# The forget bias of the attention logits as one product of three stacked fp32r parts, and the split of half of the attention output moved into the last gate group

## The chip, the cores and the metric

The kernel runs on one core of one Trainium2 chip. The metric is the device time of one execution, in microseconds (us), lower is better; what is compared are medians of several runs.

## The reference

One block of a hybrid encoder on 256 tokens of width 2048, in float32. The part that matters here is the forgetting attention with 8 heads of 128:

```python
log_fa = log_sigmoid(ff + fox_f_bias)          # (1, 256, 8)
c      = cumsum(log_fa, axis=1)
logits = where(mask, q_t . k_s / sqrt(128) + c_t - c_s, -inf)
ya     = (softmax(logits) @ v).reshape(1, 256, 1024) @ w_a_up
x      = x + (sigmoid(ga) * ya + sigmoid(gb) * yb) @ w_o
```

`yb` is a gated linear recurrence that is computed beside it; after this block come a product-key expert layer and a last norm. The term `- c_s` is the forget bias: it is the same for all queries of a head and depends on the key's position alone.

## The kernel before

Five engines have their own instruction lists, which semaphores tie together. Large products are made from parts: a weight tile of 128 x 2048 (`raw`, 1 MB, loaded by the SP queue) is rounded by ACT to `w_hi` (`hi`, L604 to L613, two halves of a unit), DVE subtracts to get `w_lo` (`lo`, L955 to L961), and TensorE adds three fp32r products (hi by hi, lo by hi, hi by lo). One such tile is a *unit*, and four units, or two for the narrow matrices, make a *group* of 512 output columns. `raw`, `w_hi` and `w_lo` have two buffers each: the load of unit u waits until `lo` of unit u-2 is done, `hi` of unit u until TensorE is done with unit u-2.

The groups follow in a fixed order, written out by hand on every engine: G_HQF, G_HIG, G_FQK, G_FV (queries, keys, values), G_GA (four gate groups, in which the attention runs), G_AUP (four groups that multiply the attention's output by `w_a_up`), G_GB, G_WO, G_WQ.

The attention is done in four pairs of heads. On TensorE `logits(pair)` (L1837 to L1848) makes four products of queries and keys (L1845) and, into the same sum, four bias products (L1846): the 8 rows `neg_c`, picked by one column of the identity that is read as 128 equal columns. Both are plain fp32, for which the trace has two records each. In the gate group n TensorE does units 0 and 1, `weighted_v(n-1)` (L1866, L1868), unit 2, unit 3, `transpose_p(n)` (L1856) and `logits(n+1)`; in the last group `transpose_p(3)` comes before unit 3 and `weighted_v(3)` behind it. DVE adds the rest of the bias and the mask (L1209), ACT takes the exponential (L697), DVE normalizes and copies the result of each pair (`copy_ya`, L1236). `neg_c` itself is made in the second value group: scan (L1172), then times -1 (L1173), which also reports `c_ready`.

The attention's output is split in two halves of four heads each: `hi_ya` on ACT (L718) and `lo_ya` on DVE (L1246), which reports `ya_split`. In the kernel before both `hi_ya(0)` and `lo_ya(0)` stand after the last gate group, `lo_ya(0)` behind `copy_ya(3)`. Each unit m of a G_AUP group waits for `ya_split` of m+1:

```python
            weighted_v(3)
            loop_two(G_AUP, natural_unit, (ya_hi, ya_lo), ya_split)
```

The loads of `keys_sb` on the POOL queue wait for `ya_split` 2 (L525).

Of the kernel before, what the change touches and what calls it, by code (L numbers as in the profile page):

```python
# [11 lines left out]
P = 128  # L12
S = 256
# [3 lines left out]
H = 8  # L17
# [12 lines left out]
COL_GB = COL_GA + D  # L30

G_HQF, G_HIG, G_FQK, G_FV, G_GA, G_AUP, G_GB, G_WO, G_WQ, G_END = 0, 4, 8, 12, 14, 18, 22, 30, 34, 38
UK = 4
HK = UK // 2

# [147 lines left out]
class Chain:  # L183
# [5 lines left out]
    def link(self, instruction):  # L189
        self.n += 1  # L190
        instruction.then_inc(self.sem, 1)
        self.engine.wait_ge(self.sem, self.n + self.turn)
# [10 lines left out]
def build(nc, x, norm1_g, w_in, fox_f_bias, hg_lb_logits, hg_norm_g, w_a_up, w_b_up, w_o, norm2_g,  # L203
          peer_wq, peer_keys, peer_u, v_gather, v_dense, norm_f_g, out):
    fp32, u32, f32r = mybir.dt.float32, mybir.dt.uint32, mybir.dt.float32r
    ALU, ACT, AX = mybir.AluOpType, mybir.ActivationFunctionType, mybir.AxisListType
# [13 lines left out]
    with ctx:  # L220
        def sb(name, shape, dt=fp32):
            return ctx.enter_context(nc.sbuf_tensor(name, shape, dt))

        def sem(name):
            return ctx.enter_context(nc.semaphore(name))


        ident = sb("ident", [P, P])
        fox_mask = sb("fox_mask", [P, S])
# [2 lines left out]
        wff = sb("wff", [P, KD, H])  # L232
        wff_hi, wff_lo = sb("wff_hi", [P, KD, H], f32r), sb("wff_lo", [P, KD, H], f32r)
        ff_bias = sb("ff_bias", [H, 1])
        c_tok = sb("c_tok", [P, NT, H])
        lb = sb("lb", [P, 4, H])
        stat = sb("stat", [P, 6, 16])
        fstat = sb("fstat", [P, 3, 16])
# [8 lines left out]
        def at(name, kib, shape, dt=fp32):  # L247
            return nc.alloc_sbuf_tensor_at(name, [P, *shape], dt, offset=arena_at + int(kib * 1024))
# [16 lines left out]
        ya_hi = at("ya_hi", 128, [H, S], f32r)  # L265
# [20 lines left out]
        ff_room = at("ff_room", 200, [2 * KB])  # L286
# [49 lines left out]
        yaT = A2[:, 0:2 * HW].rearrange("p (h s) -> p h s", h=H)  # L336
        keys_sb = A2[:, 0:2 * HW].rearrange("p (u d) -> p u d", d=P)

        ff = T2[0:H, 0:4 * S].rearrange("p (n s) -> p n s", s=S)
        neg_c = ff_room[0:H, 0:S]  # L340
        iota_p = ff_room[:, S:S + P]

        acc = ctx.enter_context(nc.psum_tensor("acc", [P, 2, 2 * GW], fp32))
# [27 lines left out]
        diff_ready, decay_ready, level_ready = sem("diff_ready"), sem("decay_ready"), sem("level_ready")  # L371
        wff_hi_ready, wff_ready = sem("wff_hi_ready"), sem("wff_ready")
        ff_in, ff_abs, ff_exp = sem("ff_in"), sem("ff_abs"), sem("ff_exp")
        ff_log, c_ready, attn_ready, q_scaled = sem("ff_log"), sem("c_ready"), sem("attn_ready"), sem("q_scaled")
        fv_ready, gain_free, hg_gain_in = sem("fv_ready"), sem("gain_free"), sem("hg_gain_in")
        o_ready, ob_ready, ob_hi_ready, ob_split = sem("o_ready"), sem("ob_ready"), sem("ob_hi_ready"), sem("ob_split")
        logit_ready, exp_ready, p_ready = sem("logit_ready"), sem("exp_ready"), sem("p_ready")
        pT_ready, ya_in, ya_hi_ready, ya_split = sem("pT_ready"), sem("ya_in"), sem("ya_hi_ready"), sem("ya_split")
# [222 lines left out]
        def _(act):  # L601
            a = nc.scalar

            def hi(g, m, i=0, per=0):  # L604


                u = UNIT0[g] + m
                act.wait_ge(raw_landed[m % 2], (u // 2 + 1) * 16 + i * per * 8)
                for h in range(2):
                    if u >= 2 or per:  # L610
                        act.wait_ge(unit_done, 2 * (u - 2) + h + 1 + i * per * 2)
                    k = slice(h * HK, (h + 1) * HK)
                    a.activation(w_hi[:, m % 2, k, :], raw[:, m % 2, k, :], ACT.Copy).then_inc(hi_ready, 1)  # L613
# [86 lines left out]
            def gate_a(n):  # L700
# [3 lines left out]
                act.wait_ge(ga_ready, n + 1)  # L704
                act.sem_inc(acc_free[n % 2], 1)

            for n in range(4):
                hi(G_GA + n, 0)
                hi(G_GA + n, 1)
                exps(n)  # L710
                if n:
                    gate_a(n - 1)
                hi(G_GA + n, 2)
                hi(G_GA + n, 3)

            def hi_ya(n):
                act.wait_ge(ya_in, n + 1)
                a.activation(ya_hi[:, 4 * n:4 * n + 4, :], yaT[:, 4 * n:4 * n + 4, :], ACT.Copy).then_inc(ya_hi_ready, 1)  # L718

            hi_ya(0)  # L720
            hi(G_AUP, 0)
            hi_ya(1)
            hi(G_AUP, 1)
            gate_a(3)
# [220 lines left out]
        def _(dve):  # L945
            v = nc.vector
            steps = Chain(dve, dve_step)
            link = steps.link
# [6 lines left out]
            def lo(g, m):  # L955

                for h in range(2):
                    dve.wait_ge(hi_ready, 2 * (UNIT0[g] + m) + h + 1)
                    k = slice(h * HK, (h + 1) * HK)
                    v.tensor_tensor(w_lo[:, m % 2, k, :], raw[:, m % 2, k, :], w_hi[:, m % 2, k, :].bitcast(fp32),  # L960
                                    ALU.subtract).then_inc(lo_ready, 1)  # L961
# [17 lines left out]
            def lo_h(n, second=False):  # L979
# [16 lines left out]
                                        op0=ALU.mult, op1=ALU.mult, accum_out=stat[:, 0, 0:1]))  # L996
# [79 lines left out]
            for h in range(H):  # L1076
                last = v.tensor_scalar(f[:, h * S:(h + 1) * S], k_hg[:, h * S:(h + 1) * S], lb[:, 1, h:h + 1],
                                       lb[:, 0, h:h + 1], ALU.mult, ALU.add)
# [55 lines left out]
            lo(g + 3, 3)  # L1134

            dve.wait_ge(consts_ready, 2)
            for n in range(4):
                g = G_FQK + n
                lo(g, 0)
                if n:  # L1140
                    place(2 * n - 1)
                lo(g, 1)
                if n == 0:
                    hig(3)
                    copied(G_HIG + 3)
                    dve.sem_inc(hgate_in, 1)
                else:
                    fqk(n - 1)
                times(2 * n)
                lo(g, 2)  # L1150
                lo(g, 3)
                place(2 * n)
                times(2 * n + 1)
# [16 lines left out]
                                        op0=ALU.min, op1=ALU.subtract))  # L1170
            link(v.memset(ff[:, 0, :], 1.0))
            link(v.tensor_tensor_scan(ff[:, 1, :], ff[:, 0, :], ff[:, 2, :], 0.0, ALU.mult, ALU.add))  # L1172
            v.tensor_scalar(neg_c, ff[:, 1, :], -1.0, None, ALU.mult).then_inc(c_ready, 1)  # L1173
            lo(G_FV + 1, 0)
            place(LEVELS)
            dve.wait_ge(scr_free[0], use_number("diagonala"))
# [57 lines left out]
            def copy_ya(pair):  # L1234
                half = scratch(f"pv{pair}")
                v.tensor_copy(yaT[:, 2 * pair:2 * pair + 2, :],  # L1236
                              scr[:, half, :].rearrange("p (b s) -> p b s", b=2)[:, :, 0:S]
                              ).then_inc(scr_free[half], 1)
                if pair % 2:
                    dve.wait_ge(scr_free[half], use_number(f"pv{pair}"))  # L1240
                    dve.sem_inc(ya_in, 1)

            def lo_ya(n):
                dve.wait_ge(ya_hi_ready, n + 1)
                k = slice(4 * n, 4 * n + 4)
                v.tensor_tensor(ya_lo[:, k, :], yaT[:, k, :], ya_hi[:, k, :].bitcast(fp32),  # L1246
                                ALU.subtract).then_inc(ya_split, 1)

            for n in range(4):
                g = G_GA + n  # L1250
                lo(g, 0)
                if n == 0:
                    copy_group(G_FV + 1, fv[:, :, GW:2 * GW])
                    copied(G_FV + 1)
                    dve.sem_inc(fv_ready, 1)
                lo(g, 1)
                shift(n)
                if n == 0:
                    copy_o(0)
                else:  # L1260
                    copy_pT(n - 1)
                lo(g, 2)
                normalize(n)
                if n == 3:
                    copy_ya(2)
                lo(g, 3)
                if n in (1, 2):
                    copy_ya(n - 1)
            copy_pT(3)
            lo(G_AUP, 0)  # L1270
            copy_ya(3)
            lo_ya(0)
            lo_ya(1)
            lo(G_AUP, 1)

# [395 lines left out]
            for n in range(2):  # L1671
                cols = slice(n * DW // 2, (n + 1) * DW // 2)
                v.scalar_tensor_tensor(out=y_dense[:, 1, cols], in0=y[1][:, cols], scalar=stat[:, 3, 1:2],
                                       in1=gain_f[:, YHALF[n]], op0=ALU.mult, op1=ALU.mult).then_inc(y_ready, 1)
# [3 lines left out]
        def _(pe):  # L1678
            t_ = nc.tensor
# [121 lines left out]
            to = scr[0:H, half, 0:S]  # L1801
            for k in range(KD):
                t_.matmul(to, wff_hi[:, k, :], hT_hi[:, k, :], start=k == 0, stop=False)
                t_.matmul(to, wff_lo[:, k, :], hT_hi[:, k, :], start=False, stop=False)
                last = t_.matmul(to, wff_hi[:, k, :], hT_lo[:, k, :], start=False, stop=k == KD - 1)
# [12 lines left out]
            for t in range(NT):  # L1818
                last = t_.transpose(scr[:, half, t * H:(t + 1) * H], ff[:, 1, t * P:(t + 1) * P], ident[0:H, 0:H])
# [17 lines left out]
            def logits(pair):  # L1837

                half = enter(f"qk{pair}")
                for b in range(2):  # L1840
                    h = 2 * pair + b
                    for t in range(NT):
                        at0, width = b * GW + (0, P)[t], (t + 1) * P
                        to = scr[:, half, at0:at0 + width]
                        t_.matmul(to, fqT[:, h, t * P:(t + 1) * P], fkT[:, h, 0:width], start=True, stop=False)  # L1845
                        last = t_.matmul(to, ident[0:H, h:h + 1].to_broadcast([H, P]), neg_c[:, 0:width],  # L1846
                                         start=False, stop=True)
                done(f"qk{pair}", last)  # L1848

# [20 lines left out]
                done(f"pv{pair}", last)  # L1870

            pe.wait_ge(q_scaled, 1)
            logits(0)
            hg_output(0)

# [60 lines left out]
            for g in range(G_WO + 1, G_WQ):  # L1936
                for m in range(4):
                    natural_unit(g, m, hT)
                    if m == 2:
                        n = g - G_WO - 1  # L1940
# [127 lines left out]
```

## Time and profile before

| | us |
|---|---|
| median of 3 runs | 2040.73 (2038.14 to 2041.2) |
| profiled execution | 2036.46 |
| its span, first to last instruction | 2034.7 |
| TensorE busy | 1430.0 (70%) |
| DVE busy | 1630.8 (80%) |

Section 2 of the profile page cuts the span into 40 slices of 50.9 us; each digit is the busy share in tenths. The gate groups fall in slices 8 to 10. The chain of waits lists the work that ended last in order of time: a row's duration there is the time until the next step of the chain, not the time in which the instruction was under way.

### The profile page before, as it was taken

How to read it: one execution, taken by the hardware profiler on the slowest of the kernel's cores; microseconds unless marked ns; L12 is line 12 of the kernel's file. 1: busy time of each engine (PE TensorE's matmuls, PEld its weight loads, DVE VectorE, ACT ScalarE, POOL GpSimd, SP SyncE). 2: the span in 40 equal slices, each digit the busy share in tenths (PEclk: the TensorE clock that was granted, in tenths of full speed). 3: DMA queues.
4: the chain of work that ended last, by engine and by line, in shares of the span. 5: the costliest groups of instructions: out<-in, count | busy, mean ns of one | idle time of the engine just before them, and what ended most of it. 6: DMA issues, size and time to landing. Idle time of an engine off the chain costs nothing.

```text
span 2034.7 us, 22867 instructions
## 1 busy us (share of the span) xinstructions
PE 1430.0 (70%) x7933; PEld 1246.2 (61%) x7933; DVE 1630.8 (80%) x2131; ACT 890.4 (44%) x1266; POOL 989.8 (49%) x699
## 2 busy tenths in 40 slices
PE   6999999999999999910000002222359999999997
PEld 6988998877888889900000001211247888888886
DVE  6466775555755556889999999977989999999998
ACT  4354443344443445211111226567756444444444
POOL 1001220000000000177888888888888768888882
PEclk9999999999999999965555555555569999999999
DMA  6556434544565554799999999999955999999996
GB/s 220 179 184 202 149 126 144 173 145 158 176 205 188 199 189 154 273 398 404 420 417 412 421 405 422 415 413 422 420 230 202 393 383 390 390 406 401 385 389 231
DMA packets 145661, 601.83 MB, mean 296 GB/s; under 512 B 14720, under 2 KB 14736, under 8 KB 110096
## 3 DMA queue, kind: packets, MB, share of 16 engines
q0 software_dynamic: 58048, 364.41, 44.2%
q1 hardware_dynamic: 87504, 236.02, 33.1%
q8 instruction: 61, 1.00, 0.2%
q14 instruction: 48, 0.39, 0.1%
HBM read 598.29 MB, written 2.10 MB: 295 GB/s over the span
## 4 chain that ended last, share of the span: by engine, by line
PE 57%; DVE 14%; issue 13%; POOL 7%; DMA 6%; ACT 1%; DVEq 0%; POOLq 0%; SPq 0%; ACTq 0%
PE acc L1727 8%; PE acc L1728 7%; PE acc L1729 7%; POOL slots L542 6%; DVE slots L1479 6%; PE acc L1708 4%; PE acc L1711 4%; PE acc L1710 4%; PE acc L2034 3%; PE scr L2035 3%; DMA slots<-in_peer_u,expert 3%; PE acc L2035 3%; PE scr L2034 3%; PE scr L2036 3%; PE acc L2036 3%
## 5 line engine op out<-in xcount | busy, mean ns | idle before, releaser
L960 DVE TENSOR_TENSOR w_lo<-raw,w_hi 128x1024 fp32r<-128x1024 f32 x272 | 337.9, 1264 | 221.3 <-ACT w_hi L613 217.9
L1479 DVE SCALAR_TENSOR_TENSOR slots<-slots,acc 128x2048 f32<-128x2048 f32 x188 | 424.6, 2285 | 43.0 <-DMA slots<-in_peer_u,expert 40.8
L613 ACT ACTIVATE w_hi<-raw 128x1024 fp32r<-128x1024 f32 x272 | 282.8, 1056 | 373.4 <-PE acc L1729 188.6
L565 POOL DMA_INDIRECT starts<-in_v_gather,expert x256 | 365.9, 1429 | 92.3 <-DVE X L1629 71.6
L542 POOL DMA_INDIRECT slots<-in_peer_u,expert x256 | 248.6, 971 | 241.3 <-DVE expert L1451 145.5
L550 POOL TENSOR_TENSOR slots<-slots,N 128x2048 f32<-128x2048 f32 x62 | 280.6, 4525 | 35.4 <-DMA slots<-in_peer_u,expert 35.2
L894 ACT ACTIVATE v_hi<-v_raw 128x1344 fp32r<-128x1344 f32 x128 | 170.5, 1332 | 261.4 <-PE scr L2036 185.8
L807 ACT ACTIVATE slots<-slots 128x2048 f32<-128x2048 f32 x62 | 118.4, 1910 | 339.9 <-POOL slots L550 339.9
L1991 PE MATMUL scr<-hot_a,hot_b 128*128 128x128 f32 x448 | 92.4, 372 | 220.5 <-DVE hot_b L1524 158.1
L1629 DVE SCALAR_TENSOR_TENSOR X<-starts,weight,X 128x704 f32<-128x704 f32 x256 | 242.0, 945 | 1.0 <-DMA starts<-in_v_gather,expert 0.7
L1727 PE MATMUL acc<-w_hi,hT_hi 128*128 128x512 f32 x576 | 226.5, 393 | 0.8 <-DVE w_lo L960 0.8
L1728 PE MATMUL acc<-w_lo,hT_hi 128*128 128x512 f32 x576 | 224.9, 391 | 0.0
L1729 PE MATMUL acc<-w_hi,hT_lo 128*128 128x512 f32 x576 | 224.9, 390 | 0.0
L1991 PEld LDWEIGHTS scr<-hot_a,hot_b 128*128 128x128 f32 x448 | 80.4, 270 | 233.9 <-issue 212.3
L1646 DVE TENSOR_TENSOR v_lo<-v_raw,v_hi 128x1344 fp32r<-128x1344 f32 x128 | 199.2, 1556 | 10.3 <-issue 8.1
L1708 PE MATMUL acc<-hT_hi,w_hi 128*128 128x256 f32 x512 | 145.7, 285 | 0.7 <-DVE hT_lo L985 0.7
L1711 PE MATMUL acc<-hT_hi,w_lo 128*128 128x256 f32 x512 | 144.9, 283 | 0.0
L1710 PE MATMUL acc<-hT_lo,w_hi 128*128 128x256 f32 x512 | 144.9, 283 | 0.0
L2034 PE MATMUL acc<-v_hi,e_hi 128*128 128x512 f32 (+1 forms) x384 | 141.3, 368 | 4.4 <-DVE v_lo L1646 2.4
L2035 PE MATMUL scr<-v_lo,e_hi 128*128 128x512 f32 (+1 forms) x384 | 140.5, 366 | 0.0
L2035 PE MATMUL acc<-v_lo,e_hi 128*128 128x512 f32 (+1 forms) x384 | 140.4, 366 | 0.0
L2034 PE MATMUL scr<-v_hi,e_hi 128*128 128x512 f32 (+1 forms) x384 | 139.8, 364 | 0.0
(297 smaller groups left out, 3096.1 us busy)
## 6 DMA issues: line engine op xcount, KB each, us to landing
raw<-in_w_in SPq DMA_DIRECT2D x88, 1024.0 KB, 5.0
v_raw<-in_v_dense SPq DMA_DIRECT2D x128, 672.0 KB
raw<-in_w_o SPq DMA_DIRECT2D x16, 1024.0 KB, 5.0
raw<-in_peer_wq SPq DMA_DIRECT2D x16, 1024.0 KB, 4.9
raw<-in_w_a_up SPq DMA_DIRECT2D x8, 1024.0 KB, 5.2
raw<-in_w_b_up SPq DMA_DIRECT2D x8, 1024.0 KB, 5.1
slots<-in_peer_u,expert POOLq DMA_INDIRECT x256
starts<-in_v_gather,expert POOLq DMA_INDIRECT x256
```

The lines of the kernel that those rows point to most:

```text
L542: pool.indirect_dma_start(slots[j][:, :], None, u_rows, bass.IndirectOffsetOnAxis(ap=expert[:, t, k:k + 1], axis=0)).then_inc(row_landed[j ...
L550: g.tensor_tensor(slots[j][:, :], slots[j][:, :], N1[:, q // NSEL, :], ALU.mult).then_inc(product_ready, 1)
L565: pool.indirect_dma_start(starts[j][:, :], None, v_gather[:, :], bass.IndirectOffsetOnAxis(ap=expert[:, s // NSEL, s % NSEL:s % NSEL + 1], ...
L613: a.activation(w_hi[:, m % 2, k, :], raw[:, m % 2, k, :], ACT.Copy).then_inc(hi_ready, 1)
L960: v.tensor_tensor(w_lo[:, m % 2, k, :], raw[:, m % 2, k, :], w_hi[:, m % 2, k, :].bitcast(fp32), ALU.subtract).then_inc(lo_ready, 1)
L1479: v.scalar_tensor_tensor(out=slots[j][:, :], in0=slots[j][:, :], scalar=1.0, in1=row, op0=ALU.mult, op1=ALU.mult, accum_out=hid_sum[:, t, ...
L1629: v.scalar_tensor_tensor(out=X[:, t, 0:CW], in0=starts[start_at(s)][:, :], scalar=weight[:, t, k:k + 1], in1=X[:, t, 0:CW], op0=ALU.mult, ...
L1727: t_.matmul(to, hi_[:, kk, cols], w_hi[:, m % 2, k, :], start=kk == 0, stop=False)
L1728: t_.matmul(to, hi_[:, kk, cols], w_lo[:, m % 2, k, :], start=False, stop=False)
L1729: last = t_.matmul(to, lo_[:, kk, cols], w_hi[:, m % 2, k, :], start=False, stop=end and k == UK - 1)
L2034: t_.matmul(to, eh, v_hi[:, n % 2, cols], start=False, stop=False, skip_group_check=True)
L2035: t_.matmul(to, eh, low[:, cols], start=False, stop=False, skip_group_check=True)
```

## The change

- The bias is no longer kept as 8 rows of fp32, but as three parts, whose sum it is: the value rounded to fp32r, the rest rounded to fp32r, and what is left. They lie in one fp32r tile `neg_c` of 72 rows, at rows 0, 32 and 64; the other rows are zero. A tile `c_pick` of 72 x 8 holds three stacked identities. The bias product of a head becomes one fp32r product with 72 rows.
- DVE gets three small instructions ahead of group G_FQK, which zero `neg_c` and make `c_pick`, and behind the scan eight in place of one: four that make the parts and the remainders, three that copy them to their rows, and the multiplication by -1, which is now the first part. `c_ready` is reported behind the scan, and a new semaphore `neg_c_ready` behind the last copy; TensorE waits for it ahead of `logits(0)`.
- `hi_ya(0)` stands on ACT ahead of `hi` of the last unit of the last gate group, `lo_ya(0)` on DVE ahead of `lo` of that unit, behind `copy_ya(2)`.

```diff
+        c_pick = sb("c_pick", [C_ROWS, H], f32r)
-        neg_c = ff_room[0:H, 0:S]
+        neg_c = at("neg_c", 200, [S], f32r)[0:C_ROWS, :]
+        ff_part = at("ff_part", 172, [2, S], f32r)[0:H, :, :]
@@ ACT, gate groups
                 hi(G_GA + n, 2)
+                if n == 3:
+                    hi_ya(0)
                 hi(G_GA + n, 3)
-            hi_ya(0)
             hi(G_AUP, 0)
@@ DVE, ahead of G_FQK
+            link(v.tensor_scalar(neg_c, fox_mask[0:C_ROWS, :], 0.0, None, ALU.mult))
+            link(v.tensor_tensor(fstat[0:C_ROWS, 0, 0:H], ident[0:C_ROWS, C_AT[0]:C_AT[0] + H],
+                                 ident[0:C_ROWS, C_AT[1]:C_AT[1] + H], ALU.add))
+            link(v.tensor_tensor(c_pick[:, :], fstat[0:C_ROWS, 0, 0:H], ident[0:C_ROWS, C_AT[2]:C_AT[2] + H], ALU.add))
@@ DVE, behind the scan
-            v.tensor_scalar(neg_c, ff[:, 1, :], -1.0, None, ALU.mult).then_inc(c_ready, 1)
+            dve.sem_inc(c_ready, 1)
+            link(v.tensor_scalar(ff_part[:, 0, :], ff[:, 1, :], -1.0, None, ALU.mult))
+            link(v.scalar_tensor_tensor(out=ff[:, 0, :], in0=ff[:, 1, :], scalar=-1.0,
+                                        in1=ff_part[:, 0, :].bitcast(fp32), op0=ALU.mult, op1=ALU.subtract))
+            link(v.tensor_copy(ff_part[:, 1, :], ff[:, 0, :]))
+            link(v.tensor_tensor(ff[:, 2, :], ff[:, 0, :], ff_part[:, 1, :].bitcast(fp32), ALU.subtract))
+            for at0, piece in zip(C_AT, (ff_part[:, 0, :].bitcast(fp32), ff_part[:, 1, :].bitcast(fp32), ff[:, 2, :])):
+                last = v.tensor_copy(neg_c[at0:at0 + H, :], piece)
+            last.then_inc(neg_c_ready, 1)
@@ DVE, last gate group
                     copy_ya(2)
+                    lo_ya(0)
                 lo(g, 3)
@@ DVE, behind it
             copy_ya(3)
-            lo_ya(0)
             lo_ya(1)
@@ TensorE, logits
-                        last = t_.matmul(to, ident[0:H, h:h + 1].to_broadcast([H, P]), neg_c[:, 0:width],
+                        last = t_.matmul(to, c_pick[:, h:h + 1].to_broadcast([C_ROWS, P]), neg_c[:, 0:width],
                                          start=False, stop=True)
             pe.wait_ge(q_scaled, 1)
+            pe.wait_ge(neg_c_ready, 1)
             logits(0)
```

## Rows read from the trace of the kernel before

**Rows 1.** Section 2 of the page: TensorE's busy tenths, 40 slices.

```profile
PE   6999999999999999910000002222359999999997
```

**Rows 2.** Busy time by stretch: PE, PEld, DVE, ACT, POOL (instructions), PEclk, DMA share, GB/s.

```profile
377.00:497.00 120.00, 117.65 (x530) 93.43 (x530) 65.96 (x101) 56.26 (x77) 0.05 (x1) 0.98 0.45 149
497.00:560.00 63.00, 63.00 (x281) 52.23 (x280) 45.69 (x40) 27.16 (x28) 1.18 (x1) 0.98 0.56 184
...
438.30:441.80 3.50, 3.50 (x9) 2.65 (x9) 3.15 (x9) 1.88 (x7) 0.00 (x0) 0.54 0.70 265
...
496.30:499.80 3.50, 3.50 (x10) 2.74 (x9) 2.62 (x3) 1.79 (x2) 1.23 (x1) 0.55 0.24 44
```

**Rows 3.** Chain of waits through the logits of the last pair: start, duration, engine, tile, line.

```profile
464.08 0.22 PE scr L1845 x2
464.31 0.41 PE scr L1846 x2
464.72 0.63 PE scr L1845 x2
465.35 0.62 PE scr L1846 x2
465.97 0.42 PE scr L1845 x2
...
468.05 0.43 PE acc L1727
468.48 0.23 PE acc L1728
```

**Rows 4.** Chain rows of fp32 products that use all 128 rows; one line's weight loads.

```profile
289.35 3.57 PE scr L1777 x32
...
479.17 0.43 PE scr L1866 x2
...
L1777 PEld LDWEIGHTS scr<-T x32: 190/192/192, 289.1 to 292.5; 128*128 128x128 f32 x32
```

**Rows 5.** Timeline of TensorE: second and last of 48 fp32r products, 256 columns each.

```profile
321.27 0.28 PE L1804 MATMUL scr<-hT_hi,wff_lo 128*8 128x256 f32 x1
...
326.68 0.28 PE L1805 MATMUL scr<-hT_lo,wff_hi 128*8 128x256 f32 x1
```

**Rows 6.** Chain of waits where the gate groups end and G_AUP begins.

```profile
493.44 0.70 DVE A L1236
...
494.28 1.24 DVE ya_lo L1246
...
495.76 0.49 PE acc L1727
```

**Rows 7.** Timeline of DVE where instructions are added; in brackets idle time before, and releaser.

```profile
196.90 2.42 DVE L960 TENSOR_TENSOR w_lo<-raw,w_hi 128x1024 fp32r<-128x1024 f32 x2 [3.02 <-ACT w_hi L613]
...
341.69 0.28 DVE L1173 TENSOR_SCALAR ff_room<-T 8x256 f32<-8x256 f32 x1
...
350.66 1.35 DVE L1127 COPY_PREDICATED A<-masks,scr 128x1024 f32<-128x1024 uint32 x1 [4.97 <-PE scr L1777]
```

**Rows 8.** Timelines of ACT (two rows) and DVE (two rows) in the last gate group.

```profile
479.20 1.06 ACT L613 ACTIVATE w_hi<-raw 128x1024 fp32r<-128x1024 f32 x1 [1.60 <-PE acc L1729]
480.16 1.04 ACT L718 ACTIVATE ya_hi<-A 128x1024 fp32r<-128x1024 f32 x1
...
486.67 0.96 DVE L1229 COPY T<-scr 128x768 f32<-128x768 f32 x1 [3.20 <-PE scr L1856]
487.77 2.36 DVE L960 TENSOR_TENSOR w_lo<-raw,w_hi 128x1024 fp32r<-128x1024 f32 x2
```

**Rows 9.** Timelines of DVE and TensorE in the third G_AUP group.

```profile
509.69 1.23 DVE L960 TENSOR_TENSOR w_lo<-raw,w_hi 128x1024 fp32r<-128x1024 f32 x1 [0.69 <-ACT w_hi L613]
...
514.28 2.36 DVE L960 TENSOR_TENSOR w_lo<-raw,w_hi 128x1024 fp32r<-128x1024 f32 x2
...
519.28 0.39 PE L1727 MATMUL acc<-w_hi,ya_hi 128*128 128x512 f32 x1
```

More of the change, by code:

```diff
@@ L32 @@
 G_HQF, G_HIG, G_FQK, G_FV, G_GA, G_AUP, G_GB, G_WO, G_WQ, G_END = 0, 4, 8, 12, 14, 18, 22, 30, 34, 38
+C_AT = (0, 32, 64)
+C_ROWS = C_AT[-1] + H
 UK = 4
@@ L373, in build @@
         ff_in, ff_abs, ff_exp = sem("ff_in"), sem("ff_abs"), sem("ff_exp")
-        ff_log, c_ready, attn_ready, q_scaled = sem("ff_log"), sem("c_ready"), sem("attn_ready"), sem("q_scaled")
+        ff_log, c_ready, neg_c_ready, attn_ready, q_scaled = sem("ff_log"), sem("c_ready"), sem("neg_c_ready"), sem("attn_ready"), sem("q_scaled")
         fv_ready, gain_free, hg_gain_in = sem("fv_ready"), sem("gain_free"), sem("hg_gain_in")
@@ L705, in gate_a, with hi_ya @@
                 act.sem_inc(acc_free[n % 2], 1)
+            def hi_ya(n):
+                act.wait_ge(ya_in, n + 1)
+                a.activation(ya_hi[:, 4 * n:4 * n + 4, :], yaT[:, 4 * n:4 * n + 4, :], ACT.Copy).then_inc(ya_hi_ready, 1)
             for n in range(4):
@@ L713, in _ @@
                 hi(G_GA + n, 2)
+                if n == 3:
+                    hi_ya(0)
                 hi(G_GA + n, 3)
-            def hi_ya(n):
-                act.wait_ge(ya_in, n + 1)
-                a.activation(ya_hi[:, 4 * n:4 * n + 4, :], yaT[:, 4 * n:4 * n + 4, :], ACT.Copy).then_inc(ya_hi_ready, 1)
-            hi_ya(0)
             hi(G_AUP, 0)
```

## The prediction, written before the change was run

> **What bounds the kernel now.** Three views, from wide to narrow. Section 2 of the page shows TensorE busy at 9 tenths or more in slices 2 to 17, and the attention falls in the middle of them [rows 1]. The table by stretch makes that exact: from 377 to 497 us, which is the four gate groups with the attention, TensorE is busy 117.65 of 120 us, DVE 65.96 and ACT 56.26; from 497 to 560 us it is busy 63 of 63 [rows 2]. So the time here is TensorE's own list of instructions plus its stops, and a microsecond taken from that list moves everything behind it, if DVE, ACT and the loads keep up. The chain of waits then says what the microseconds are. It runs through TensorE alone, with one exception at 493.4 us, where it goes to DVE: a copy of 0.70, `lo_ya` of 1.24, and TensorE starts again at 495.76 [rows 6]. That is the stop of 2.35 us which the table shows as 120 less 117.65. The chain also holds the logits, pair by pair [rows 3], and that is what the change's first half touches.
>
> **Bias product.** What a pair costs now: the first four chain steps are 0.22, 0.41, 0.63 and 0.62; the second head repeats them with 0.42 in place of 0.22; together 3.96 us. The fp32r product behind the pair then takes 0.43 where its neighbour takes 0.23 [rows 3]. The sum to the end of that product is 4.39.
>
> The 0.42 beside the 0.22 is the reading that matters. Both are the same query-key product with 128 columns and 128 rows; the first follows transposes of 128 rows, the second an 8-row bias product. Elsewhere, 16 such products of 128 rows take 3.57 us, 0.22 each, and one with 256 columns takes 0.43 [rows 4], while here it takes 0.63. So a product that follows one of another height costs 0.20 more, whichever way the height changes, and also when the next is fp32r (0.43 against 0.23). There are eight such changes per pair: seven between its eight products and one behind it. Not the data type does this, since the 0.22 is fp32 as well.
>
> The new bias product has 72 rows. The trace has no product of that height, so the question is whether it counts as full height. The two bounds are: no change of height is left (0 of eight), or all eight stay. I take the first: of the two heights that the rows show, 72 is nearer to 128 than to 8. The Trainium skill, TensorEngine Tiling (Tiling Modes, Key Properties), says that a change of tiling mode drains the engine, and lists row tiles of 32 and 64 and none between 64 and 128. By that page 72 rows are in the mode of 128 rows and the drains go; the 0.20 agrees with it for 8 rows, and no row here shows 72.
>
> There is a rule that speaks against it. Sixteen products of 128 rows need 32 weight loads of 0.19 us, 6.1 us together, and still take 3.57 [rows 4], so loads at full height do hide behind products. The Trainium skill, TensorE: Matmul & The Clock Gate (Part 3, The mechanism), says that weight loads overlap with running products only where the row groups differ. By that rule a 72-row product among 128-row products would expose a load at every step, 0.19 each; the sum would then be that of the rival with all drains. The 3.57 us speaks against it here.
>
> Its own duration: 46 intervals between fp32r products of 256 columns take 326.68 - 321.27 = 5.41 us, 0.12 each [rows 5]. For 128 columns no fp32r row exists. The bounds are half of that, 0.06, and the fp32 value, 0.22 [rows 4]; I take 0.12, because the nearest row is fp32r and one product should not cost more than the one with twice the columns. So a pair becomes 2 x (0.22 + 0.43) for the query-key products, 4 x 0.12 = 0.48 for the bias, 0.23 for the product behind: 2.01 us. Gain 4.39 - 2.01 = 2.38 per pair, 9.5 us for four (8.7 to 10.0 by the bounds 0.22 and 0.06).
>
> **Split of the first half.** `lo_ya(0)` leaves the chain, and TensorE can go from `weighted_v(3)` straight to the first G_AUP unit, whose weights are ready at 487.77 + 2.36 = 490.13 us [rows 8]. What goes is the stop, 2.35, and 0.26 in the first product (0.49 against 0.23) [rows 3, 6]: 2.6 us. What is late next is the second half, which the second unit needs. It still ends at 493.4 + 0.7 (copy) + 1.1 (ACT) + 1.2 (DVE) = 496.6; the second unit comes 24 products of 0.23, 5.5 us, after 493.4, so at 498.9, and its weights are made right behind, first half at 497.8. Cover 1.1 us; if that is gone, the cost is what is missing.
>
> Where the moved instructions go: ACT waits 1.60 us for TensorE ahead of the second half of the last unit's `hi`, and `hi_ya` of 1.04 fits into that [rows 8]. On DVE `lo_ya` delays the last unit's `lo` by 1.2 us; behind that `lo` DVE idles 3.20 us until the transposes are done, and the unit starts only after the transposes [rows 8]. On the SP queue the load of the second G_AUP unit waits for that `lo` and starts 1.2 us later; its `hi` stands behind `hi_ya(1)` on ACT, which can't begin before the copy at 493.44 [rows 6], while DVE has the delayed `lo` done by 486.67 [rows 8]: 6.8 us for the load, which hide it. The POOL queue's load of the keys waits for the second half, which doesn't move.
>
> **Added on DVE.** The three instructions ahead of G_FQK write 72 x 256 and twice 72 x 8. The nearest row is 0.28 us for 8 x 256 [rows 7]; with gaps that is about 1 us, in front of a `lo` that DVE waits 3.02 us for [rows 7]. Behind the scan seven more instructions of 0.3 us, 2.1 us (twice that as the upper bound), delay the next unit's `lo`; but DVE idles 4.97 us ahead of L1127 at 350.66, waiting for TensorE, so both bounds vanish in it [rows 7]. Without that cover they would cost 2.1. The new wait for `neg_c_ready` is met at about 344 us; TensorE comes to it long after the products that L1127 takes at 350.66. I count nothing. One SP load is granted 1 us later there, inside the same idle time.
>
> **Clock.** Two stretches of 3.5 us ran at a mean granted clock of 0.54 and 0.55, thus nearly all at 1.2 GHz in place of 2.4: from 438.3, right behind the logits of the third pair, and from 496.3, right behind the stop [rows 2]. Each lost 3.5 x 0.45 = 1.6 us. Before the second the engine stood still for 2.35 us; the change takes that away, and I count the 1.6 as won. Before the first it did logits with their drains; the other three pairs had the same and no such stretch, so this is less sure. With the drains gone I count it as won too (bounds: 1.6 lost again elsewhere, 1.6 won). Together 3.2.
>
> **Sum.** 9.5 + 2.6 + 3.2 = 15.3 us off the profiled execution, 2036.46, which gives 2021.2. That execution lies 4.3 below the median of the runs, 2040.73. The gain is the same in either, so the forecast is 2040.7 - 15.3 = 2025.4.
>
> **The rivals.**
> - *DVE becomes the bound in G_AUP.* TensorE would start these groups 4 us earlier behind `weighted_v(3)` (2.6 and 1.6), but DVE's list doesn't: the second half, the loads it grants and `lo` at 509.69 depend on 493.4, and there DVE waited only 0.69 us for what TensorE sets [rows 9]. From there it runs without a gap to `lo` at 514.28, whose first half ends at 515.5, while TensorE takes it at 519.28: 3.8 us of cover [rows 9]. With DVE 0.7 earlier and TensorE 4 earlier, 0.5 is left. If I misjudge this by 2 us, TensorE stands for 1.5 and the clock may fall (1.6): 2028.5.
> - *The 72-row product still drains.* All eight changes stay; only the bias itself gets shorter, from 2.06 to 4 x (0.20 + 0.12) = 1.28 per pair, 3.1 for four. With 2.6 and one clock stretch, 7.3: 2033.4. For it: the trace knows only 8 and 128 rows.
> - *The bias gains nothing:* narrow fp32r products of 72 rows pay for drains and fp32 passes. Then 2.6 and 1.6 are left: 2036.5. Against it: 0.12 at 256 columns [rows 5].
> - *Slower.* If the bias gains nothing and TensorE still drains, each pair may be followed by a half-clock stretch as the third one is now [rows 2], and a stop in G_AUP by others. Each costs 1.6. To undo the 2.6 and reach 4.1 more than before it takes five stretches over the two of now: 2040.7 - 2.6 + 8.0 = 2046. Below two more it isn't slower at all. Against it: three of four pairs show none.
>
> **How the numbers follow.** Chances: forecast 0.67, DVE bound 0.12, drains 0.14, no gain of the bias 0.05, slower 0.02. The forecast's own bounds are 10.0 + 2.6 + 3.2 = 15.8 and 8.7 + 2.6 + 0 = 11.3, so 2025 to 2029.5; the runs before spread by 3, which takes the low end to 2023. The range goes on to the drains at 2033 and leaves out most of the last two: 2023 to 2033. About 0.2% (4 us) is what a measurement of this kernel can tell from no change. All cases but the last two are faster by more; that of no gain lies on the bound, half of it each way: faster 0.95, same 0.03, slower 0.02.
>
> **What would show it.** In the chain the pair's query-key products at 0.22 and 0.43, the bias products at 0.12, the product behind at 0.23; no DVE between `weighted_v(3)` and G_AUP; no stretch near 0.5 of the clock from 377 to 560 us; TensorE busy in all of the G_AUP groups. Wrong it would be by 0.42 and 0.63 in the query-key rows, by TensorE waiting for L960 near 515, or by stretches at half clock in other places.

## The result, and the profile after

The changed kernel takes 2021.46 us, the median of six runs (2018.6 to 2023.0). The kernel before, beside it, took 2039.43 (six runs, 2035.8 to 2042.51): the ratio is 0.9916 with an interval of 0.9906 to 0.9925. The forecast was 2025.4 with a range of 2023 to 2033. The time lies 1.5 us below that range. The profiled execution of the changed kernel took 2022.94, its span is 2021.2.

The first view is the chain of waits through the logits of the last pair, as in [rows 3] (L1862 is the query-key product, L1863 the bias product, L1744 the fp32r product behind):

```profile
455.94 0.66 PE scr L1873 x6
456.60 0.22 PE scr L1862 x2
456.82 0.06 PE scr L1863
456.88 0.48 PE scr L1862 x2
457.37 0.12 PE scr L1863
457.49 0.22 PE scr L1862 x2
...
458.25 0.12 PE scr L1863
458.38 0.24 PE acc L1744
458.61 0.23 PE acc L1745
```

From the first product to the end of the one behind it is 458.61 - 456.60 = 2.01 us, where 4.39 stood before. The steps of 0.41, 0.42, 0.62 and 0.63 are gone, and so is the 0.43 of the product behind. The new product takes 0.06 with 128 columns and 0.12 with 256.

Then the chain where the gate groups end [rows 6]. It no longer leaves TensorE:

```profile
482.86 0.43 PE scr L1883 x2
483.29 0.22 PE scr L1885 x2
483.51 0.23 PE acc L1744
483.74 0.23 PE acc L1745
```

The table by stretch, with its columns as in [rows 2]: the gate groups, their last part with the start of G_AUP, and G_AUP with what follows.

```profile
383.00:490.00 107.00, 107.00 (x506) 89.64 (x505) 64.77 (x101) 55.87 (x77) 1.23 (x1) 1.00 0.48 159
480.00:498.00 18.00, 18.00 (x83) 15.00 (x82) 8.99 (x8) 6.97 (x8) 1.23 (x1) 1.00 0.66 225
498.00:545.00 47.00, 47.00 (x217) 39.06 (x216) 37.85 (x34) 21.39 (x22) 0.00 (x0) 1.00 0.54 183
```

TensorE is busy without a stop, and the granted clock is 1.00 throughout. Both stretches of half clock of [rows 2] are gone.

### The profile page after: what moved, and what is told of

It is laid out like the page before. It is cut to its first block, busy times and chain, and to the rows that moved or that the text cites. A ratio compares the mean times of both kernels' runs of the same rounds, so it can differ in the third digit from the quotient of the medians.

```text
span 2021.2 us, 22845 instructions
## 1 busy us (share of the span) xinstructions
PE 1418.1 (70%) x7917; PEld 1242.4 (61%) x7917; DVE 1632.0 (81%) x2140; ACT 889.3 (44%) x1266; POOL 980.3 (48%) x699
## 4 chain that ended last, share of the span: by engine, by line
PE 56%; DVE 15%; issue 13%; POOL 7%; DMA 7%; ACT 1%; DVEq 0%; POOLq 0%; SPq 0%; ACTq 0%
PE acc L1744 7%; PE acc L1746 7%; PE acc L1745 7%; DVE slots L1496 6%; POOL slots L546 6%; PE acc L1725 4%; PE acc L1727 4%; PE acc L1728 4%; PE acc L2052 3%; PE scr L2053 3%; PE acc L2053 3%; PE scr L2052 3%; PE acc L2054 3%; PE scr L2054 3%; DMA slots<-in_peer_u,expert 3%
## 5 line engine op out<-in xcount | busy, mean ns | idle before, releaser
L1496 DVE SCALAR_TENSOR_TENSOR slots<-slots,acc 128x2048 f32<-128x2048 f32 x188 | 424.6, 2284 | 43.9 <-DMA slots<-in_peer_u,expert 41.6
L569 POOL DMA_INDIRECT starts<-in_v_gather,expert x256 | 353.8, 1382 | 104.7 <-DVE X L1646 84.6
L1744 PE MATMUL acc<-w_hi,hT_hi 128*128 128x512 f32 x576 | 225.7, 392 | 0.8 <-DVE w_lo L965 0.8
```

The costliest lines, as they stand in the source:

```text
L569: pool.indirect_dma_start(starts[j][:, :], None, v_gather[:, :], bass.IndirectOffsetOnAxis(ap=expert[:, s // NSEL, s % NSEL:s % NSEL + 1], ...
L1496: v.scalar_tensor_tensor(out=slots[j][:, :], in0=slots[j][:, :], scalar=1.0, in1=row, op0=ALU.mult, op1=ALU.mult, accum_out=hid_sum[:, t, ...
L1744: t_.matmul(to, hi_[:, kk, cols], w_hi[:, m % 2, k, :], start=kk == 0, stop=False)
```

## Where the time went, stage by stage

The table holds the lengths of four stages in us. They run between starts of products in the timeline of TensorE: up to the second value group's first product, from there to the first of G_AUP, to the first of G_GB, and to the end of the span. Five profiles of either kernel and two of the experiments below are in it.

| | start | attention | G_AUP | rest | span |
|---|---|---|---|---|---|
| before, of the prediction | 352.1 | 143.7 | 45.3 | 1493.7 | 2034.7 |
| before, four others | 351.0 to 353.8 | 143.7 each | 43.6, 43.6, 45.3, 43.7 | 1493.6 to 1498.6 | 2035.8 to 2038.3 |
| after, five | 351.8 to 353.8 | 129.9 each | 43.7, in one 43.9 | 1493.7 to 1499.2 | 2020.5 to 2026.5 |
| bias alone | 353.8 | 132.5 | 43.7 | 1489.5 | 2019.4 |
| split alone | 351.9 | 141.1 | 44.8 | 1492.9 | 2030.7 |

In the middle stages the five profiles of a kernel agree within 0.2 us, but for the 1.6 in G_AUP, which before shows in two of five. Nearly all scatter lies in the first and the last stage, which the change touches only by the small DVE instructions of the first. Their sum is 1848.8 on average in either kernel. From the profile of before to that of after the middle stages lose (143.7 + 45.3) - (129.9 + 43.7) = 15.4 us. The sum of the forecast was 15.3. The two executions themselves differ by 13.5, since the later one lost 1.3 in the first stage and 0.6 in the last.

## The experiments

**Each half alone.** "Bias alone" puts the split of the first half back to where it was:

```diff
                 hi(G_GA + n, 2)
-                if n == 3:
-                    hi_ya(0)
                 hi(G_GA + n, 3)
+            hi_ya(0)
@@
                     copy_ya(2)
-                    lo_ya(0)
                 lo(g, 3)
@@
             copy_ya(3)
+            lo_ya(0)
             lo_ya(1)
```

> The stacked bias product alone; the split of the first half stays behind the last gate group as before. Theory A (each step of the sum was right, and the executions of before hold more stretches at half clock behind logits than the profiled one did): 9.5 us from the logits and 1.6 us for each half-clock stretch behind them, of which before has more than one in the median, so 11 to 14.5 us faster than before; the stop of 2.35 us at the end of the gate groups stays, with a half-clock stretch behind it. Theory B (the 2.7 us that the forecast missed are scatter of the medians alone): 11.1 us faster.

"Split alone" keeps the moved split and takes the 8 rows of fp32 back (in part):

```diff
-        neg_c = at("neg_c", 200, [S], f32r)[0:C_ROWS, :]
+        neg_c = ff_room[0:H, 0:S]
@@
-                        last = t_.matmul(to, c_pick[:, h:h + 1].to_broadcast([C_ROWS, P]), neg_c[:, 0:width],
+                        last = t_.matmul(to, ident[0:H, h:h + 1].to_broadcast([H, P]), neg_c[:, 0:width],
```

> The moved split alone; the bias stays an 8-row fp32 product. Both theories: the stop of 2.35 us and the slow start behind it go (2.6 us), and with them the half-clock stretch behind the stop (1.6 us): 4.2 us faster than before, if the logits' own half-clock stretches stay as they are. Rival (the stretch behind the stop was not caused by the stop): 2.6 us.

Bias alone: 2025.4 (2021.14 to 2027.81), ratio 0.9944 (0.9931 to 0.9957). Split alone: 2036.17 (2032.39 to 2037.83), ratio 0.9991 (0.9982 to 0.9999). The before of both had 2037.36.

With the bias alone the attention stage is 143.7 - 132.5 = 11.2 us shorter: four pairs of 2.38 and one stretch of half clock of 1.6, together 11.1. The stop of the split is still there, as the chain shows:

```profile
483.67 0.23 PE scr L1884 x2
...
483.93 0.70 DVE A L1252
...
484.77 1.24 DVE ya_lo L1262
486.00 0.24 issue
486.25 0.49 PE acc L1743
```

From 483.91 to 486.25 TensorE stands, as before, and yet no stretch of half clock follows:

```profile
486.30:545.00 58.70, 58.70 (x267) 48.84 (x268) 43.07 (x38) 25.91 (x27) 1.23 (x1) 1.00 0.59 197
```

So the stop alone doesn't bring the clock down, as the forecast's clock term had it for the second stretch.

With the split alone the attention stage is 2.6 us shorter, as forecast, and a stretch of half clock still follows the logits of the last pair:

```profile
463.00:475.00 12.00, 12.00 (x44) 8.74 (x45) 6.17 (x12) 8.02 (x14) 0.00 (x0) 0.86 0.29 95
```

But G_AUP takes 44.8, where the kernel before without half clock in that stage and the changed one take 43.6 to 43.9. The list of TensorE's waits in that stage has one:

```profile
PE acc L1729 <- DVE w_lo L962: 0.6, 1, 0.6
```

The wait is 0.6, and two restarts at 0.50 and 0.46 in place of 0.23 add the rest of the 1.2. That is the first rival, DVE as the bound in G_AUP, in small. The 4.2 us that were expected did not come: the ratio of 0.9991 is 1.8 us (0.2 to 3.7).

**The same code again.** The kernel before ran against itself, and the changed kernel again.

> The kernel before once more, for its profile and its spread. Theory A: this second profile shows another number of half-clock stretches between 377 and 510 us than the first one, which had two, and executions with more of them are longer by 1.6 us each. Theory B: two again, in the same places.

> The changed kernel once more on the chip of the other three. Theory A: 17 to 18.5 us faster than before, and no stretch at half clock between 377 and 560 us in this profile either. Theory B: 15.3 us faster.

> The kernel before for the third time. If identical code gives medians that differ from build to build as much as the forecast missed (2 to 4 us), the miss is scatter; if this median and its company agree within 1 us, the miss has a cause in the change. From the group GB to the end the three profiles of this code should then show the same time within 4 us, with no trend against the changed kernel.

> The changed kernel for the third time, together with the kernel before on the same chip. Terms of the sum that the traces bear out (logits 9.6, stop 2.6, one or two half-clock stretches): 13.8 to 15.4 us faster. If it is again 17 or 18, something behind the gate groups is faster as well, and the time from the group GB to the end must be shorter than in the profiles of before.

The kernel before against itself: 2041.69 (12 runs) to 2037.36 (23 runs), ratio 1.0013 (1.0004 to 1.0022); another time 2038.22 to 2037.0, ratio 1.0 (0.999 to 1.001). The changed kernel: 2021.03, ratio 0.9923 (0.991 to 0.9935), and 2022.89, ratio 0.9922 (0.9906 to 0.9937), that is 15.7 and 15.9 us less. Identical code thus came out 0.13% apart with an interval that leaves out 1, and its two medians lie 4.3 us apart. All runs of before together, 94 with the first profiled execution, have a median of 2038.1 and a mean of 2038.3, with a standard deviation of 2.4, and lie between 2032.8 and 2043.1. The 18 of the changed kernel have a median of 2022.4 and a mean of 2022.2 (2018.6 to 2028.2). The difference of the means is 16.1 with a standard error of 0.6.

Two more profiles of either kernel were taken to see how often before has which stretches.

> The kernel before, fourth profile. If the rest comes from the clock: three half-clock stretches or more between 377 and 510 us. If it is scatter: one or two, and the time from the group GB to the end between 1492 and 1498 us, as in the other profiles of both kernels.

> The kernel before, fifth profile. If the rest comes from the clock: three half-clock stretches or more between 377 and 510 us. If it is scatter: one or two, and 1492 to 1498 us from the group GB to the end.

> The changed kernel, fourth profile. No half-clock stretch between 377 and 560 us; the time from the group GB to the end between 1492 and 1499 us if nothing behind the gate groups is faster, below 1491 if something is.

> The changed kernel, fifth profile. No half-clock stretch between 377 and 560 us; 1492 to 1499 us from the group GB to the end if nothing behind the gate groups is faster, below 1491 if something is.

They took 2037.49 and 2038.68, and 2022.66 and 2024.72. The rows by stretch, first of a repeated profile of before, then of one of these two:

```profile
463.00:475.00 12.00, 12.00 (x48) 8.71 (x47) 5.14 (x11) 7.51 (x13) 0.00 (x0) 0.86 0.44 155
```

```profile
438.00:445.00 7.00, 7.00 (x23) 5.09 (x24) 3.67 (x9) 3.94 (x10) 0.00 (x0) 0.76 0.48 151
496.00:503.00 7.00, 6.11 (x20) 4.87 (x21) 4.37 (x5) 4.27 (x5) 1.23 (x1) 0.76 0.41 114
```

12 us at 0.86 lost 12 x 0.14 = 1.7 us; 7 us at 0.76 lost 7 x 0.24 = 1.7, twice. Of the five profiles of before, three have one stretch of half clock, behind the logits of the last pair, and two have two, behind those of the third pair and behind the stop. None has three, so no profile shows a further loss of clock that the change could have won. The five of the changed kernel have none. What decides between the two patterns stays open.

**What makes the product drain.** The trace of before couldn't tell height from data type for a product of 72 rows. Three kernels separate them. The diffs show a part of each edit; kernels with fewer parts leave out the rest of the bias. 40 rows, two parts:

```diff
-C_AT = (0, 32, 64)
+C_AT = (0, 32)
```

> The changed kernel with two parts of the bias in place of three (the third is left out), so that the fp32r product has 40 rows, not 72. Theory (height decides, and 72 rows count as full height): 40 rows are another height, each query-key product of 128 columns takes 0.42 again, and a pair some 3.6 us to the end of the product behind it. Rival (the cost of 0.20 belongs to 8 rows or to fp32 alone): 2.0 us per pair as with 72 rows.

72 rows in plain fp32:

```diff
-        c_pick = sb("c_pick", [C_ROWS, H], f32r)
+        c_pick = sb("c_pick", [C_ROWS, H])
@@
-        neg_c = at("neg_c", 200, [S], f32r)[0:C_ROWS, :]
+        neg_c = at("neg_c", 200, [S])[0:C_ROWS, :]
```

> The changed kernel with the same three stacked parts in 72 rows, but the product in plain fp32. Theory (height decides): query-key products at 0.22 and 0.48 as in the changed kernel, bias products at 0.22 and 0.43 to 0.48, no 0.20 at any step, 2.9 us per pair against 4.4 before. Rival (fp32r took the cost away): 4.4 us per pair.

8 rows in fp32r, one part:

```diff
-C_AT = (0, 32, 64)
+C_AT = (0,)
```

> The changed kernel with the first part of the bias alone (the other two are left out), one fp32r product of 8 rows. Theory (height decides): 0.20 at every change of height, query-key products 0.42 and 0.63, a pair 3.3 to 3.6 us. Rival (fp32r alone does it): 2.0 us per pair. Together with the 72 rows in fp32 this tells the height from the data type.

They took 2026.82, 2026.96 and 2030.09. With the scatter above these three single times say little; the chain says what is wanted. First 40 rows of fp32r, then 72 rows of fp32:

```profile
459.43 0.22 PE scr L1862 x2
459.65 0.25 PE scr L1863
459.90 0.63 PE scr L1862 x2
460.53 0.31 PE scr L1863
460.84 0.42 PE scr L1862 x2
...
462.45 0.43 PE acc L1744
462.88 0.23 PE acc L1745
```

```profile
456.71 0.22 PE scr L1862 x2
456.93 0.22 PE scr L1863 x2
457.15 0.43 PE scr L1862 x2
457.59 0.43 PE scr L1863 x2
458.02 0.22 PE scr L1862 x2
...
459.34 0.24 PE acc L1744
459.57 0.23 PE acc L1745
```

With 40 rows every step is 0.19 or 0.20 longer than without a change of height: 0.25 for 0.06, 0.31 for 0.12, 0.63 for 0.43, 0.42 for 0.22, 0.43 for 0.24. The chain with 8 rows of fp32r has the same eight durations as that with 40, and both pairs take 3.45 us. With 72 rows of fp32 no step carries the 0.20: the products take 0.22 and 0.43, as those beside them, and the pair 2.86. So the height decides, not the type. 72 rows count as full height, 40 do not. Of the 2.38 that a pair gains, the height alone gives 4.39 - 2.86 = 1.53, and fp32r the remaining 0.85. The Trainium skill, TensorEngine Tiling (Tiling Modes, Key Properties), with a drain at every change of tiling mode and no row tile between 64 and 128, agrees with all three. The rule in the Trainium skill, TensorE: Matmul & The Clock Gate (Part 3, The mechanism), that loads overlap only where row groups differ does not: 72-row and 128-row products share row groups, and the steps of 0.22 contain two loads of 0.19.

**The cover in G_AUP.** After the change DVE's list there has next to none left. Its timeline in the changed kernel, as [rows 9] of before; in brackets the idle time ahead:

```profile
498.08 2.36 DVE L965 TENSOR_TENSOR w_lo<-raw,w_hi 128x1024 fp32r<-128x1024 f32 x2 [4.06 <-ACT w_hi L617]
...
501.49 2.28 DVE L1306 TENSOR_REDUCE stat<-T 128x16 f32<-128x2048 f32 x1
503.80 2.36 DVE L965 TENSOR_TENSOR w_lo<-raw,w_hi 128x1024 fp32r<-128x1024 f32 x2
...
505.16 0.41 PE L1744 MATMUL acc<-w_hi,ya_hi 128*128 128x512 f32 x1
```

The first half of the last `lo` ends at 503.80 + 1.23 = 505.03. TensorE starts the unit at 505.16 (last row), so 0.1 us of cover are left of the 3.8 of before; the forecast's rival counted 0.5. The idle time of 4.06 ahead of it comes from a load, by ACT's timeline:

```profile
496.91 2.01 ACT L617 ACTIVATE w_hi<-raw 128x1024 fp32r<-128x1024 f32 x2 [6.53 <-DMA raw<-in_w_a_up]
```

POOL issues the load of the keys at 486.96, when the second half is split, right ahead of this wait. Three kernels ask whether the cover is that thin and whether that load takes it. The reduction of 2.28 us in front is done twice:

```diff
             link(v.tensor_reduce(stat[:, 0, :], sq.rearrange("p (u n) -> p u n", n=P), AX.X, ALU.add))
+            link(v.tensor_reduce(stat[:, 0, :], sq.rearrange("p (u n) -> p u n", n=P), AX.X, ALU.add))
```

> The changed kernel with DVE's sum of squares in the second G_AUP group done twice: 2.3 us more on DVE between two groups. Theory (DVE has almost no cover left there, 0.14 us at the third G_AUP group): TensorE stands still for about 2.1 us ahead of that group and nowhere else. Rival (DVE has room): no stop. In the kernel before the same 2.3 us would have fitted in the cover of 3.8.

The load of the keys waits until TensorE is done with G_AUP:

```diff
             pool.wait_ge(ya_split, 2)
+            pool.wait_ge(unit_done, 2 * UNIT0[G_GB])
             pool.dma_start(keys_sb, keys_d).then_inc(keys_in, 16)
```

> The changed kernel, and the POOL queue's 1 MB load of the keys waits until the G_AUP groups are done. Theory (in G_AUP it is this load, running beside those of w_a_up, that holds up ACT and with it DVE): ACT's waits of 6.5 us for the weights in the second G_AUP group fall to about 3, and the cover of DVE at the third group grows from 0.14 us to 2 or more. The time stays as in the changed kernel, within 1 us, since TensorE doesn't stand still there in its profile either; 0.5 to 1 us less where an execution does have such a stop. Rival (the loads are late for another reason): waits and cover as before.

And both together:

> The later load of the keys and the sum of squares done twice. Theory: the 2.3 us more on DVE now fit, and the stop of 1.9 us that they caused with the early load is gone or below 0.3. Rival: the stop of 1.9 us stays.

With the reduction done twice TensorE waits in G_AUP:

```profile
PE acc L1745 <- DVE w_lo L965: 1.9, 1, 1.9
```

2.29 us more on DVE cost a wait of 1.9, and the product behind it takes 0.50 in place of 0.23; the stage grows from 43.7 to 45.9. So next to nothing of it was covered. The time, 2024.0, can't tell that from scatter. With the keys later, ACT's wait for the same load falls from 6.53 to 3.88, and `lo` comes 2.5 us earlier than at 503.80:

```profile
494.38 2.01 ACT L618 ACTIVATE w_hi<-raw 128x1024 fp32r<-128x1024 f32 x2 [3.88 <-DMA raw<-in_w_a_up]
```

```profile
501.27 2.36 DVE L966 TENSOR_TENSOR w_lo<-raw,w_hi 128x1024 fp32r<-128x1024 f32 x2
```

The time is that of the changed kernel: 2021.63 (2018.28 to 2024.8), ratio 0.9916 (0.9902 to 0.9931), and G_AUP takes 43.7, since there was no stop to remove. With both, the stop of 1.9 is gone:

```profile
498.00:545.00 47.00, 47.00 (x217) 39.17 (x216) 37.60 (x34) 20.43 (x21) 1.24 (x1) 1.00 0.60 201
```

TensorE is busy 47 of 47, G_AUP takes 43.7 again, and the time was 2025.85. So the load of the keys beside those of `w_a_up` takes some 2.5 us of DVE's cover. It costs nothing in the profiles of the changed kernel as it is, and keeping it away gives a reserve, not time.

## Why the prediction was right and wrong

**The logits.** 2.38 per pair were forecast, 4.39 - 2.01 = 2.38 came, but out of two misses that cancel; that the sum agrees so closely is luck. The bias product with 128 columns takes 0.06, the lower bound, not the 0.12 taken; one with 256 takes 0.12 as read from [rows 5]. Behind the product of 0.06 the query-key product takes 0.48, not 0.43. The argument that one product should not cost more than one with twice the columns was true and too weak: half the columns cost half. Why the 0.48, no run tells. A weight load of 0.19 that doesn't fit beside a product of 0.06 could do it; that is only argued.

**72 rows.** The choice, full height, held, and the kernels with 40 rows and with 72 rows of fp32 show that it was height that mattered. The rival with all drains would have left every pair at 3.45.

**The split.** 2.6 us were forecast and came: the stage is 2.6 shorter with the split alone, and 132.5 - 129.9 = 2.6 shorter on top of the bias. The second half was late as calculated: it ends at 485.42 + 1.23 = 486.7, and the second unit starts at 488.84. Its weights are made from 486.56, first half at 487.8, so the cover is 1.05. The forecast said 1.1; its own terms (493.4 + 0.7 + 1.1 + 1.2) give 496.4, not 496.6, and so 1.3. `hi_ya(0)` on ACT fits where it was put:

```profile
466.42 1.04 ACT L713 ACTIVATE ya_hi<-A 128x1024 fp32r<-128x1024 f32 x1
...
476.12 1.06 ACT L617 ACTIVATE w_hi<-raw 128x1024 fp32r<-128x1024 f32 x1 [1.60 <-PE acc L1746]
```

On DVE the idle time ahead of the copy of the transposes falls from 3.20 [rows 8] to 2.06 and takes the moved `lo_ya` of 1.2 up:

```profile
476.77 0.96 DVE L1246 COPY T<-scr 128x768 f32<-128x768 f32 x1 [2.06 <-PE scr L1873]
```

**Added on DVE.** The three instructions ahead of G_FQK take 0.28, 0.16 and 0.16, and the next `lo` still finds DVE idle for 2.42 us (3.02 before). The eight behind the scan run from 343.09 to 345.53, 2.1 us more than the one that was there [rows 7], as forecast. The idle time behind, 4.97 before, is still there:

```profile
351.95 1.35 DVE L1132 COPY_PREDICATED A<-masks,scr 128x1024 f32<-128x1024 uint32 x1 [4.06 <-PE scr L1794]
```

**DVE as the bound in G_AUP.** The rival's sum was nearly right: it left 0.5 us of cover, and 0.1 is there. The changed kernel shows no wait there in five profiles, but in one of them the first product of the third group takes 0.40 in place of 0.23, and G_AUP 43.9. The split alone has a wait of 0.6, and the kernel with 72 rows of fp32 one of 1.0, behind a wait for the same load of 8.04. So it lay nearer than the chance of 0.12 said. It cost these two 1.2 and 1.6 us, not the 3 of the rival, since no half clock followed.

**The clock.** Here the term was too large for a typical execution. 3.2 was read from one profile that had two stretches of half clock; three of five profiles have one, so that 1.6 or 3.2 is there to be won, 2.2 on average. This error made the forecast too fast, while the result is faster still, so it can't be what missed. The reason given for the second stretch, the stop of 2.35 ahead of it, is not enough by itself: it is absent in three of five profiles of before and with the bias alone, all of which have the stop. The stretches behind the logits are gone in all profiles of the changed kernel and with the bias alone, as counted. But the reason given, the drains, isn't shown to be what brings the clock down: the kernels with 40 and with 8 rows of fp32r keep all eight drains of a pair and have no such stretch either. From 377 to 560 us, first 40 rows, then 8:

```profile
377.00:560.00 183.00, 183.00 (x834) 149.08 (x834) 114.98 (x143) 87.09 (x109) 1.23 (x1) 1.00 0.52 173
377.00:560.00 183.00, 183.00 (x836) 149.49 (x835) 116.68 (x145) 87.26 (x109) 1.23 (x1) 1.00 0.52 173
```

All six profiles with the 8 rows of fp32 have a stretch behind logits, and none of the twelve others has. What in the old product does it stays open; the kernels in between have one profile each.

**The base.** This is the step that failed. The forecast took 15.3 off 2040.73, the median of three runs, and let "the runs before spread by 3" take the low end of the range from 2025 to 2023, which is 2 us; with all 3 it would have been 2022, still above the result. But single runs of the same code have a standard deviation of 2.4. Medians of three drawn from all runs of before lie between 2036.5 and 2040.5 in 8 of 10 draws, and reach 2040.73 in about one of 13. So 2040.73 is high, 2.7 above the median of all; whether by chance alone or because whole sets of runs lie apart, as the two above with 4.3, the runs don't tell. With 2038.1 the same sum gives 2022.8, and the median of all 18 runs of the changed kernel is 2022.4. The miss (2025.43 - 2021.46 = 4.0 us without rounding) is 2.7 of base, 0.4 between the sum and the gain of all runs, and 0.9 by which the first six runs of the changed kernel lie below all 18. The gain itself was 18.0 between the first six runs of either kernel, 2.7 above the sum; over all runs it is 16.1. The profile gave a hint that the text used the wrong way: its execution, 2036.46, lay 4.3 below the median of the runs, and the forecast took that as an offset to add, not as a sign of how far single executions lie apart. The range was too narrow for the same reason, and on the low side alone: from 2038.1 - 15.8 and a spread of 2 for a median of a few runs, it would have begun at about 2020.

**What stays open.** The middle stages account for 13.6 to 13.8 us where before has one stretch, for 15.2 to 15.4 where it has both, and for 14.4 on average over the five; the means of the runs differ by 16.1, with 95% between 14.8 and 17.3. The upper part of the one and the lower of the other agree. Up to 2 us are not located: the other stages, which differ by up to 3 us and 5 us from one profile to the next of the same kernel, hide that much.

## What to carry to other kernels

In a stream of full-height products, a product with few rows costs a drain ahead of it and one behind, here 0.20 us each with 8 and with 40 rows among 128. Stacking parts until it counts as full height, as 72 rows did here, pays even though most of the rows are zeros. Before a gain is taken off a median, ask how far single executions of the same code lie apart. With three runs, the base can be as uncertain as a whole term of the sum, and one profile shows one of several patterns of the clock. Where a stop is removed, count for the engine behind it how much cover is left, and see which load could eat that.

## What the runs showed that was not expected

- An fp32r product with 128 columns takes 0.06 in a stream, half of that with 256 (0.12) and a quarter of the fp32 one (0.22), and the fp32 product behind it takes 0.48 in place of 0.43.
- The same code shows its half-clock stretches in different places and numbers from one execution to the next: one at 468 us, or two at 438 and 496.
- Two sets of runs of identical code differed by 0.13%, with an interval that leaves out no difference.
- Kernels with all the drains and an fp32r product showed no stretch of half clock.
